# One order of pieces per engine in the joined projection and DeltaNet stage

## The chip, the cores and the metric

The kernel runs as one program on all 8 cores of one Trainium2 chip; all cores do work of the same shape on data of their own, and no core waits for another. The time is in device microseconds (us), of the slowest core. Three runs of the kernel before gave 1252.62, 1252.71 and 1255.59 us; the median is 1252.71.

## The reference

One decoder layer on 16 + 2048 rows of 1024 values. What matters here is its first half:

```python
u = rmsnorm(h, attn_pre_norm[l])
q_g, k_g, v_g, a_g, b_g, z_g, q_s, k_s, v_s = jnp.split(u @ w_in[l], split_idx, axis=-1)
# gated_deltanet: short causal conv + SiLU on q, k, v; chunks of C = 64 rows
A = jnp.where(strict, jnp.einsum("bhnid,bhnjd->bhnij", kb, kc) * decay, 0.0)
T = lax.linalg.triangular_solve(eye + A, eye, left_side=True, lower=True, unit_diagonal=True)
u = jnp.einsum("bhnij,bhnjd->bhnid", T, vc * bc[..., None])
def step(S, inp):
    v_new = u_n - jnp.einsum("bhcd,bhde->bhce", w_n, S)
    o = jnp.einsum("bhcd,bhde->bhce", qd_n, S) + jnp.einsum("bhcs,bhse->bhce", qk_n, v_new)
    S = S * gl_n[..., None, None] + jnp.einsum("bhcd,bhce->bhde", kd_n, v_new)
y_s = stick_breaking(q_s, k_s, v_s, sb_norm_w[l])
h = h + rmsnorm(mix, attn_post_norm[l])          # then the feed-forward half
```

The rows of one step of `lax.scan` need the state that the step before leaves, and the inverse T of their own chunk.

## The kernel before

The program has three stages: the joined stage (`project_and_delta`, all that changes), then `stick_breaking`, then `out_and_ffn`. Between the first two the normed rows u pass through DRAM (`u_d`): the joined stage stores them ("spills"), the second loads them.

The joined stage names its work in pieces and does each on one or more engines:

- **XL, X1, X2** of one tile of 128 rows: load (SyncE); square sum (ScalarE, L801), 1/rms (GpSimd, L652 and L655), times 1/rms and the norm's weight (VectorE, L986); eight transposes on TensorE (L1240), split in a high and a low part (ScalarE L812, VectorE L994). **WL, WS**: a weight tile is loaded and split (ScalarE L818, VectorE L1023 to L1032). **SPILL**: two stores of a whole block to `u_d` (L531).
- **P(b, i, h)**: the product of key block b (6 blocks, each of 2 or 3 row tiles and up to 388 columns) with weight tile i (9: one narrow, `ab`, 4 of k, 4 of v), in three shares h of 8 matmuls (L1226). **Q(n, h)**: the same for 12 short tiles of the last rows. A product takes one of 3 PSUM banks of a ring; ScalarE empties it (L765, L767). **CV**: three more taps of the convolution on VectorE (L977). **SIL**: tanh on ScalarE (L831), two operations on GpSimd (L632, L634), store to `proj` (L538).
- **FL, F1, MS** of row tile c (17): keys loaded (L553), k times k (TensorE L1295, L1298; ScalarE L866; VectorE L1096 to L1104; GpSimd L681 to L697), matrix stored (L559). The 17 tiles are in 4 batches. For a batch, **LB** loads all small 32x32 triangles, **U** inverts them on VectorE column by column (L965, L969, end L1113), **SI** stores them, **LX** loads a tile's inverses.
- **T1 to T5**: the tile's inverse of size 64 and what is made with it (T2 is L1321, T5 is L1339). **KS, SP**: the two halves of a step of the recurrence (TensorE L1350, VectorE L1125; TensorE L1362, VectorE L1136 after GpSimd L702). 34 steps, one after the other. Steps 29 to 34 also give output (V, O, D, OT: L1408 to L1434).

What sets the order: `schedule()` builds one list, `EVENTS`. A hand-written list gives the loads and products; every other piece goes in at the first tick at which its predecessors are far enough back, by lags that are written by hand (as `EASY`, `HARD`, `GROUPS_OF`). All five engines walk this one list (L500, L636, L793, L980, L1230), each doing its part of a piece. So on every engine the parts stand in the same order.

## Time and profile before

The table is of the profiled execution and its slowest core, 4.

| what | us |
|---|---|
| the profiled execution | 1254.27 |
| span of the slowest core (others from 1231.9) | 1252.5 |
| joined stage, to its last matmul | 624.1 |
| TensorE busy in the first 624 us | 465.93 |
| VectorE, ScalarE, GpSimd busy there | 355.90, 257.03, 266.95 |
| mean granted TensorE clock of the core | 0.906 |

How to read it: a row of a timeline gives the start, the length, the engine and line, output and inputs, and in brackets the idle time just before with what ended it ("<-DMA x" is a transfer into x, "<-DVEq" is VectorE's queue). A granted clock of 1 is TensorE at full speed. The execution with the profile took 1.6 us longer than the median of the three runs.

### The profile page before, as it was taken

Reading aid. Unit: us, or ns where it says so; the run is one execution under the profiler, and the core shown is the slowest. Engines: PE = TensorE matmul, PEld = TensorE weight load, DVE = VectorE, ACT = ScalarE, POOL = GpSimd, SP = SyncE. Lnnn points to the kernel's source line nnn. Section 1 sums busy time; section 2 is a strip of 40 time slices with the busy share of each in tenths; the row PEclk is TensorE's granted clock in tenths of the full one; section 3 lists DMA queues with packets and bytes.
Section 4 is the critical chain, followed back from the end, with each engine's and each line's share of the span. In section 5 each row is a group of like instructions: output and inputs, shape, how many; then the busy total and the mean of one; then the engine's idle time right before and its main releaser. Section 6 shows DMA issues by size and latency. Waiting matters only on the chain. (4 is left out here: it accounts for less than half of the span.)

```text
span 1252.5 us, 20573 instructions; the slowest of 8 cores (1231.9 to 1252.5 us)
## 1 busy us (share of the span) xinstructions
PE 1024.0 (82%) x7725; PEld 894.1 (71%) x7725; DVE 692.3 (55%) x1206; ACT 508.7 (41%) x1089; POOL 427.5 (34%) x613
## 2 busy tenths in 40 slices
PE   2769776698776886689748999999998398999996
PEld 2668666687665675576537878787876296999995
DVE  3645458354971984854224444444446147999742
ACT  3535231374333544245222232322322367666642
POOL 1456542644443445253102232222223003344300
PEclk9889887899997898679858999999999598999998
DMA  6653524246135333141067030301000372555551
GB/s 182 175 166 99 165 66 144 51 126 192 40 96 162 106 92 85 48 108 29 23 199 236 1 101 2 101 21 52 1 1 2 102 249 79 183 183 183 188 171 34
DMA packets 113122, 132.80 MB, mean 106 GB/s; under 512 B 34720, under 2 KB 96304, under 8 KB 113024
## 3 DMA queue, kind: packets, MB, share of 16 engines
q1 hardware_dynamic: 113024, 131.49, 34.9%
q8 instruction: 62, 1.02, 0.3%
q14 instruction: 36, 0.29, 0.1%
HBM read 100.11 MB, written 31.35 MB: 105 GB/s over the span
## 5 line engine op out<-in xcount | busy, mean ns | idle before, releaser
L1226 PE MATMUL g_ring<-g_u,g_left 128*128 128x388 f32 (+2 forms) x720 | 146.7, 357 | 18.6 <-ACT g_stage L767 18.6
L1226 PE MATMUL g_ring<-g_u,g_kept 128*128 128x388 f32 (+7 forms) x816 | 154.0, 340 | 8.2 <-DVE g_u L994 6.2
L1226 PEld LDWEIGHTS g_ring<-g_u,g_left 128*128 128x128 f32 x720 | 128.8, 209 | 25.2 <-ACT g_stage L767 20.8
L1226 PEld LDWEIGHTS g_ring<-g_u,g_kept 128*128 128x128 f32 x816 | 133.8, 209 | 13.7 <-DVE g_u L994 6.4
L1658 POOL TENSOR_TENSOR s_a_row<-s_a_row,s_c_row 128x768 f32<-128x768 f32 (+5 forms) x53 | 73.6, 1389 | 187.3 <-DVE s_c_row L1763 187.3
L2148 DVE TENSOR_TENSOR f_w_lo<-f_w_raw,f_w_hi 128x1024 fp32r<-128x1024 f32 (+1 forms) x76 | 96.4, 1268 | 43.4 <-ACT f_w_hi L2073 43.1
L1864 PE MATMUL s_acc<-s_w_hi,s_u 128*128 128x512 f32 x272 | 94.3, 418 | 18.4 <-DMA s_u<-u_d 16.6
L632 POOL TENSOR_SCALAR g_stage<-g_stage 128x384 f32<-128x384 f32 (+3 forms) x56 | 63.1, 1127 | 126.1 <-ACT g_stage L831 104.7
L2209 PE MATMUL f_b_acc<-f_u_lo,f_w_hi 128*128 128x258 f32 x352 | 100.2, 285 | 0.0
L2209 PE MATMUL f_b_acc<-f_u_hi,f_w_hi 128*128 128x258 f32 x352 | 100.0, 284 | 0.0
L2209 PE MATMUL f_b_acc<-f_u_hi,f_w_lo 128*128 128x258 f32 x352 | 99.6, 283 | 0.0
L977 DVE SCALAR_TENSOR_TENSOR g_out<-g_stage,g_conv_w,g_out 128x384 f32<-128x384 f32 (+2 forms) x144 | 93.2, 647 | 7.4 <-ACT g_stage L767 2.7
L1864 PE MATMUL s_acc<-s_u,s_w_hi 128*128 128x384 f32 (+2 forms) x384 | 92.2, 327 | 0.0
L2073 ACT CAST f_w_hi<-f_w_raw 128x1024 fp32r<-128x1024 f32 (+1 forms) x76 | 77.2, 1017 | 28.1 <-PE f_b_acc L2209 23.5
L1763 DVE TENSOR_TENSOR_SCAN s_c_row<-s_c_row,s_floor 128x385 f32<-128x385 f32 (+2 forms) x84 | 71.9, 895 | 13.7 <-POOL s_c_row L1645 12.6
L1864 PEld LDWEIGHTS s_acc<-s_w_hi,s_u 128*128 128x128 f32 x272 | 54.1, 199 | 33.9 <-DMA s_u<-u_d 16.8
L1783 DVE COPY s_a_t<-s_turned 128x768 f32<-128x768 f32 (+2 forms) x40 | 35.0, 876 | 77.3 <-PE s_turned L1901 77.3
L831 ACT ACTIVATE g_stage<-g_out 128x384 f32<-128x384 f32 (+2 forms) x48 | 23.5, 490 | 117.9 <-DVE g_out L977 117.8
L1864 PEld LDWEIGHTS s_acc<-s_u,s_w_hi 128*128 128x128 f32 x384 | 66.3, 191 | 3.5 <-issue 3.2
L2209 PEld LDWEIGHTS f_b_acc<-f_u_hi,f_w_lo 128*128 128x128 f32 x352 | 66.8, 190 | 0.0
L2209 PEld LDWEIGHTS f_b_acc<-f_u_hi,f_w_hi 128*128 128x128 f32 x352 | 66.7, 190 | 0.0
L2209 PEld LDWEIGHTS f_b_acc<-f_u_lo,f_w_hi 128*128 128x128 f32 x352 | 66.6, 189 | 0.0
(266 smaller groups left out, 2344.5 us busy)
## 6 DMA issues: line engine op xcount, KB each, us to landing
f_w_raw<-w_units SPq DMA_DIRECT2D x68, 512.0 KB, 4.3
u_d<-g_u SPq DMA_DIRECT2D x8, 1536.0 KB, 11.8
s_u<-u_d SPq DMA_DIRECT2D x8, 1536.0 KB, 10.7
g_x_in_t<-h SPq DMA_DIRECT2D x16, 512.0 KB, 4.5
g_region<-proj SPq DMA_DIRECT2D x32, 256.0 KB, 3.9
proj<-g_out SPq DMA_DIRECT2D x32, 192.0 KB, 1.9
g_x_in_t<-w_in SPq DMA_DIRECT2D x12, 512.0 KB, 4.0
g_region<-w_in SPq DMA_DIRECT2D x9, 512.0 KB, 6.8
```

What stands on the lines that cost most here:

```text
L632: nc.gpsimd.tensor_scalar(from_, from_, 1.0, None, ALU.add).then_inc(raised_ok, 1)
L831: nc.scalar.activation(stage[:, n % 2, 0:w], out[:, n % OS, 0:w], ACT.Tanh).then_inc(tanh_ok, 1)
L977: nc.vector.scalar_tensor_tensor(out=to, in0=src[:, HX - k:HX - k + wid], scalar=w[:, TAPS - k:TAPS - k + 1], in1=to, op0=ALU.mult, op1=AL ...
L1226: last = nc.tensor.matmul(to, weights(tile, wt)[:, k], u[:, p, b % 2, k, cols], start=(j == 0), stop=(j == len(parts) - 1))
L1658: nc.gpsimd.tensor_tensor(a_row[0:n, r, 0:heads, 0:w], a_row[0:n, r, 0:heads, 0:w], c_row[0:n, r, 0:heads, 1:w + 1], ALU.mult).then_inc(at ...
L1763: last = nc.vector.tensor_tensor_scan(out=line, data0=line, data1=limit[:, ::-1], initial=1.0, op0=ALU.mult, op1=ALU.max)
L1783: nc.vector.tensor_copy(dst, src).then_inc(ev_ok, 1)
L1864: last = nc.tensor.matmul(to, left[lt], right[rt], start=(k == 0 and x == 0), stop=(k == KT - 1 and x == 2))
L2073: nc.scalar.copy(w_hi[:, un % SPLIT, 0:n], w_raw[:, un % RAW, 0:n]).then_inc(wh_ok, 1)
L2148: nc.vector.tensor_tensor(w_lo[:, un % SPLIT, 0:n], w_raw[:, un % RAW, 0:n], w_hi[:, un % SPLIT, 0:n].bitcast(F32), ALU.subtract).then_inc ...
L2209: last = nc.tensor.matmul(result(r)[:, 0:n], w[:, s, k], right(k, v), start=(first and i == 0), stop=(final and i == len(parts) - 1))
```

## The change

`schedule()` now plays the stage through at build time. Each piece is a chain of parts, each with an engine and a duration from a table (`TAKES`); each engine takes, whenever it is free, the startable part of the highest rank (`RANK`). What comes out is one order per engine, `ORDER[engine]`, and each engine walks its own. With it go these edits:

- Batches of row tiles (0,6), (6,11), (11,14), (14,17) become (0,3), (3,9), (9,14), (14,17). The inversion is cut in 16 pairs of columns, X2 in halves with one ring bank each, and the output tile's piece FO in three.
- The rows are scaled on ScalarE by 1/rms and then on GpSimd by the weight (new piece XS); VectorE's operation L986 is gone. Three more slots hold loaded rows, borrowed from tiles that are not yet used.
- The spill is by row tile and part: 34 stores of up to 512 KB, each put where the plan has the transfer queue nearly empty, in place of 12 stores of a block.
- Weight tile `ab` is loaded, split and multiplied with 16 columns of 128. The taps are loaded early, with the constants. The clearing of `front_k` and the stores of `proj` are pieces of their own (ZF, SO).

```diff
-    BATCHES = [(0, 6), (6, 11), (11, 14), (14, NC)]
+    BATCHES = [(0,3),(3,9),(9,14),(14,NC)]
-    GROUPS_OF = [2, 2, 2, 4]
+    PAIRS = (COLUMNS + 1) // 2
+    SPARE = 3
-    EASY, HARD = 13, 23
+        TAKES = {
+            "WS": [("ACT", 1.1), ("DVE", 1.2)], "X1": [("ACT", 1.3), ("POOL", 1.2)], "XS": [("ACT", 1.1), ("POOL", 2.5)],
...
+        RANK = {
+            "PE": "KS SP V O T5 T3 T2 T4 T1 A1 A3 F1 FO QN2 OT X2 P",
+            "DVE": "KS SP V TO A1 A2 A3 F1 D QN2 FO OT H X2 U CV CVQ WS",
+            "ACT": "T4 T5 T1 T3 T2 O F1 A3 A2 FO P X2 SIL SILQ XS X1 WS",
+            "POOL": "SE O F1 A2 TR TRO FO QN1 QN2 C C2 ZF ZC ZO P SIL SILQ XS X1",
+            "SP": "LX LB SI LC FL MS SO C XL WL C2 ST SPILL"}
...
-            add(("SPILL", b), (("X2", BLOCKS[b][1] - 1), 1))
+        for t in range(NT):
+            for part in range(2):
+                add(("SPILL", t, part), ("X2", t, 1))
...
+            if what[0] == "SPILL" and dma > now + 1.0:
+                return False
...
+                for line in by_engine[engine]:
+                    k = line[2]
+                    what = lines[line][heads_[line]]
+                    if not startable(what, k):
+                        continue
+                    parts = takes(what)
+                    end = now + parts[k][1]
+                    free[engine] = end
+                    if not order[engine] or order[engine][-1] != what:
+                        order[engine].append(what)
...
-    EVENTS = schedule()
+    ORDER = schedule()
+    EVENTS = ORDER["PE"]
...
-            for ev in EVENTS:
+            for ev in ORDER["SP"]:
...
-                    sp.dma_start(w_raw[:, i % 4], w_in[i]).then_inc(w_in_ok[i % 4], 16)
+                    m = slice(0, 4 * GH if i == AB else P)
+                    sp.dma_start(w_raw[:, i % 4, :, m], w_in[i, :, :, m]).then_inc(w_in_ok[i % 4], 16)
...
-                    sp.wait_ge(ul_ok, 2 * BLOCKS[b][1])
-                    for part in range(2):
-                        sp.dma_start(u_d[part, :, :, start_of(b):start_of(b) + w],
-                                     u[:, part, b % 2, :, HX:HX + w].bitcast(F32)).then_inc(spilled[b % 2], 16)
+                    t, part = a
+                    sp.wait_ge(ul_ok, 2 * t + 2)
+                    sp.dma_start(u_d[part, :, :, r0:r0 + n], u[:, part, b % 2, :, tile_cols(t)[0]].bitcast(F32))\
+                      .then_inc(spilled[b % 2], 16)
...
+                elif kind == "XS":
+                    pool.wait_ge(scaled_ok, t + 1)
+                    nc.gpsimd.tensor_tensor(x_slot(t)[0:n], x_slot(t)[0:n], w_row[0:n], ALU.mult).then_inc(u_ok, 1)
...
+                elif kind == "XS":
+                    act.wait_ge(rstd_ok, t + 1)
+                    nc.scalar.activation(x_slot(t)[0:n], x_slot(t)[0:n], ACT.Copy, scale=rstd_x[0:n, t:t + 1])\
+                      .then_inc(scaled_ok, 1)
...
-                if kind == "X1":
-                    dve.wait_ge(rstd_ok, t + 1)
-                    nc.vector.scalar_tensor_tensor(out=x_in_t[0:n, t % 2], in0=x_in_t[0:n, t % 2], scalar=rstd_x[0:n, t:t + 1],
-                                                   in1=w_row[0:n], op0=ALU.mult, op1=ALU.mult).then_inc(u_ok, 1)
```

Three places of the engines' orders follow. The rows give the line, the operation, output and inputs, the shape, and how many in a row.

The first is TensorE around the first T2 of the stage, which needs the first batch's inverse. L1226 (after: L1394) is a product, L1321 (L1488) is T2, L1295 and L1298 (L1462, L1465) are F1, L1330 (L1497) is T3. Before:

```order
L1226 MATMUL g_ring<-g_u,g_left 128x388 x24
L1321 MATMUL g_b_m<-g_x,g_m_low 32x32 x8
L1295 MATMUL g_b_m<-g_front_k 64x64 x8
L1298 MATMUL g_b_m<-g_g_tri,g_half_later 128x256
L1226 MATMUL g_ring<-g_u,g_kept 128x256 x10
L1330 MATMUL g_b_m<-g_y,g_u 32x32 x8
```

After (L1407 is a transpose of X2):

```order
L1407 MATMUL g_ring<-g_ident,g_x_in_t 128x128 x12
L1394 MATMUL g_ring<-g_u,g_left 128x388 x96
L1394 MATMUL g_ring<-g_u,g_kept 16x256 x16
L1394 MATMUL g_ring<-g_u,g_kept 128x260 x24
L1462 MATMUL g_b_m<-g_front_k 64x64 x8
L1465 MATMUL g_b_m<-g_g_tri,g_half_later 128x256
L1407 MATMUL g_ring<-g_ident,g_x_in_t 128x128 x4
L1488 MATMUL g_b_m<-g_x,g_m_low 32x32 x8
```

The first T2 now has 664 product matmuls ahead of it, and had 624; the product of `ab` (16x256) has 16 rows out. The third F1, which ends the first batch now, has 320 ahead, and had 200; the fourteenth 1200, and had 1032; all products are 1536 in both.

The second is VectorE where the third inversion has ended and the fourth begins. L977 is the convolution, L1125 and L1136 (L1293, L1304) are the two halves of a step, L1032 (L1201) is a split of a short weight tile, L965 and L969 (L1142, L1146) one column of the inversion. Before:

```order
L977 SCALAR_TENSOR_TENSOR g_out<-g_stage,g_conv_w,g_out 128x384 x3
L1125 SCALAR_TENSOR_TENSOR g_r<-g_b_r,g_e_cum,g_v_scaled 128x128 x2
L1032 TENSOR_TENSOR g_kept<-g_x_in_t,g_kept 128x1024
L1136 TENSOR_TENSOR g_state<-g_state_e,g_b_s 128x512
L977 SCALAR_TENSOR_TENSOR g_q<-g_stage,g_conv_w,g_q 128x264 x3
L1125 SCALAR_TENSOR_TENSOR g_r<-g_b_r,g_e_cum,g_v_scaled 128x128 x2
L1032 TENSOR_TENSOR g_kept<-g_x_in_t,g_kept 128x1024
```

After:

```order
L1281 COPY g_blk<-g_inv 80x1024
L1201 TENSOR_TENSOR g_kept<-g_x_in_t,g_kept 128x1024 x3
L1304 TENSOR_TENSOR g_state<-g_state_e,g_b_s 128x512
L1142 TENSOR_TENSOR g_outer<-g_blk,g_inv 48x31
L1146 TENSOR_TENSOR g_inv<-g_inv,g_outer 48x31
L1142 TENSOR_TENSOR g_outer<-g_blk,g_inv 48x60
L1146 TENSOR_TENSOR g_inv<-g_inv,g_outer 48x30x2
L1293 SCALAR_TENSOR_TENSOR g_r<-g_b_r,g_e_cum,g_v_scaled 128x128 x2
```

The third inversion (now five row tiles, the copy of 80 rows ends it) has no step between its columns, and step 18's second half stands behind it; the fourth has one or two pairs of columns between the halves of eight steps.

The third is TensorE near the end of the products. L1350 (L1517) and L1362 (L1529) are the halves of a step, L1305 and L1312 (L1472, L1479) are T1 and T4's transposes, L1339 (L1506) is T5. Before:

```order
L1362 MATMUL g_b_s<-g_r,g_region 128x128 x4
L1339 MATMUL g_b_t<-g_kd,g_x 64x128 x8
L1226 MATMUL g_ring<-g_u,g_kept 128x268 x8
L1350 MATMUL g_b_r<-g_state,g_region 64x128 x4
L1305 MATMUL g_b_t<-g_ident,g_region 128x128 x4
L1330 MATMUL g_b_m<-g_y,g_u 32x32 x8
L1226 MATMUL g_ring<-g_u,g_kept 128x268 x16
L1362 MATMUL g_b_s<-g_r,g_region 128x128 x4
```

After:

```order
L1394 MATMUL g_ring<-g_u,g_kept 128x264 x8
L1529 MATMUL g_b_s<-g_r,g_region 128x128 x4
L1497 MATMUL g_b_m<-g_y,g_u 32x32 x8
L1472 MATMUL g_b_t<-g_ident,g_region 128x128 x4
L1517 MATMUL g_b_r<-g_state,g_region 64x128 x4
L1479 MATMUL g_b_t<-g_ident,g_region 128x128 x4
L1529 MATMUL g_b_s<-g_r,g_region 128x128 x4
L1488 MATMUL g_b_m<-g_x,g_m_low 32x32 x8
```

The last product stood among the steps past the T2 of row tile 14, which had 1400 product matmuls ahead; now the last stands behind step 18's first half, and steps 19 to 34 have none between them.

## Rows read from the trace of the kernel before

**Rows 1.** Timeline of TensorE (start, length, group): first products, first matmul of the next stage.

```profile
28.47 4.62 PE L1226 MATMUL g_ring<-g_u,g_kept 128*128 128x272 f32 x24 [1.66 <-DVEq L1000]
...
640.69 0.79 PE L1864 MATMUL s_acc<-s_w_hi,s_u 128*128 128x512 f32 x1 [16.62 <-DMA s_u<-u_d]
```

**Rows 2.** Busy us by stretch: length, PE, PEld, DVE, ACT, POOL; PEclk, DMA, GB/s.

```profile
235.00:297.00 62.00, 55.44 (x637) 48.22 (x636) 32.47 (x68) 39.19 (x117) 29.47 (x46) 0.99 0.46 125
...
391.00:481.00 90.00, 72.72 (x680) 61.28 (x677) 62.79 (x132) 43.52 (x121) 41.53 (x52) 0.93 0.31 84
481.00:556.00 75.00, 57.23 (x488) 48.51 (x487) 52.35 (x113) 30.12 (x84) 31.33 (x34) 0.74 0.29 78
556.00:624.00 68.00, 60.76 (x568) 45.11 (x566) 23.32 (x56) 27.58 (x92) 18.05 (x29) 0.96 0.12 35
sum 624.00, PE 465.93 PEld 404.03 DVE 355.90 ACT 257.03 POOL 266.95; mean PE 58.24 PEld 50.50 DVE 44.49 ACT 32.13 POOL 33.37
```

**Rows 3.** Timeline of TensorE: F1 at L1295, first T2 at L1321.

```profile
87.84 1.12 PE L1295 MATMUL g_b_m<-g_front_k 128*64 128x64 f32 x16 [6.03 <-DMA g_front_k<-proj]
...
231.79 0.64 PE L1321 MATMUL g_b_m<-g_x,g_m_low 32*32 32x32 f32 x16 [6.74 <-DMA g_x<-inverse]
...
386.77 1.12 PE L1295 MATMUL g_b_m<-g_front_k 128*64 128x64 f32 x16 [14.74 <-DMA g_front_k<-proj]
...
469.35 0.63 PE L1295 MATMUL g_b_m<-g_front_k 128*64 128x64 f32 x16
...
556.39 0.44 PE L1321 MATMUL g_b_m<-g_x,g_m_low 32*32 32x32 f32 x16
```

**Rows 4.** Waits to 640 us: what for, total, times, longest.

```profile
PE g_b_m L1295 <- DMA g_front_k<-proj: 32.3, 4, 14.7
...
PE g_ring L1226 <- ACT g_stage L767: 19.0, 9, 4.6
```

**Rows 5.** Groups by line and form to 640 us: busy, mean ns, idle before.

```profile
L986 DVE SCALAR_TENSOR_TENSOR g_x_in_t<-g_x_in_t,g_rstd_x,g_w_row 128x1024 f32<-128x1024 f32 x16 | 21.4, 1339 | 44.8 <-POOL g_rstd_x L655 44.8
...
L710 POOL TENSOR_TENSOR g_q_sq<-g_q 128x1056 f32<-128x1056 f32 x1 | 2.0, 1951 | 0.0
...
L801 ACT ACTIVATE g_junk_x<-g_x_in_t 128x1024 bf16<-128x1024 f32 x16 | 16.9, 1056 | 11.6 <-DMA g_x_in_t<-h 11.5
```

**Rows 6.** Stretches of the third and fourth inversion, VectorE's work on `g_inv` alone.

```profile
409.00:459.30 50.30, 26.64 (x63) 0.93 0.32 91
500.00:539.60 39.60, 23.67 (x63) 0.66 0.22 67
```

**Rows 7.** Timeline of TensorE: KS at L1350, without and beside the last inversion.

```profile
502.84 1.12 PE L1350 MATMUL g_b_r<-g_state,g_region 128*64 128x128 f32 x8 [3.93 <-DVE g_state L1136]
...
513.42 0.66 PE L1350 MATMUL g_b_r<-g_state,g_region 128*64 128x128 f32 x8
...
587.66 0.66 PE L1350 MATMUL g_b_r<-g_state,g_region 128*64 128x128 f32 x8
...
593.76 0.66 PE L1350 MATMUL g_b_r<-g_state,g_region 128*64 128x128 f32 x8 [0.65 <-DVE g_state L1136]
```

**Rows 8.** DMA issues: KB each, median us to landing.

```profile
u_d<-g_u SPq DMA_DIRECT2D x8, 1536.0 KB, 11.8
...
g_x_in_t<-h SPq DMA_DIRECT2D x16, 512.0 KB, 4.5
```

**Rows 9.** Timeline of SyncE: a spill and the load of keys behind it.

```profile
372.49 1.24 SPq L531 DMA_DIRECT2D u_d<-g_u  x2
373.89 1.33 SPq L553 DMA_DIRECT2D g_front_k<-proj  x1
```

**Rows 10.** Timeline of VectorE: three taps alone, and beside GpSimd.

```profile
363.52 1.92 DVE L977 SCALAR_TENSOR_TENSOR g_out<-g_stage,g_conv_w,g_out 128x384 f32<-128x384 f32 x3
...
410.49 2.57 DVE L977 SCALAR_TENSOR_TENSOR g_out<-g_stage,g_conv_w,g_out 128x384 f32<-128x384 f32 x3
```

**Rows 11.** Timeline of GpSimd at that place.

```profile
410.71 1.29 POOL L702 TENSOR_TENSOR g_state_e<-g_state,g_e_last 128x512 f32<-128x512 f32 x1 [0.92 <-DVE g_state L1136]
```

More of the change, by code:

```diff
@@ L134, in batch_of, with columns_of @@
         return next(i for i, (c0, c1) in enumerate(BATCHES) if c0 <= c < c1)
[L136 to L138 removed]
+    def columns_of(n):
+        return range(2 * n, min(2 * n + 2, COLUMNS))
     def lanes(s):
@@ new lines, in schedule, with share_time, takes @@
+        RANK = {
[5 rows of a table added]
+        RANK = {engine: {kind: n for n, kind in enumerate(kinds.split())} for engine, kinds in RANK.items()}
+        def share_time(what):
+            w = width(what[1]) + HX if what[0] == "P" else QW + HX
+            per = 2 if what[0] == "P" and what[2] == AB else 3
+            return KT * per / SHARES * max(0.11, 0.00046 * w)
+        def takes(what):
+            kind = what[0]
+            if kind in ("P", "Q"):
+                after = TAKES[kind] + ([("POOL", 2.0)] if kind == "Q" and SHORT_TILES[what[1]][0] == "z" else [])
+                return [("PE", share_time(what))] + (after if what[-1] == SHARES - 1 else [])
+            if kind == "FO":
+                return ([("PE", 0.8), ("ACT", 0.5)], [("PE", 0.8), ("ACT", 0.9), ("POOL", 1.0)], [("PE", 0.4), ("DVE", 1.0)])[what[2]]
+            if kind == "U":
+                return [("DVE", sum(COLS[j] for j in columns_of(what[2])) + (1.2 if COLUMNS - 1 in columns_of(what[2]) else 0.0))]
+            return TAKES[kind]
@@ new lines, in schedule @@
+        for b in range(NBK):
+            add(("H", b), b and ("X2", BLOCKS[b - 1][1] - 1, 1), b >= 2 and ("P", b - 2, NL - 1, last_share),
+                *[("SPILL", t_, part) for t_ in (tiles_in(b - 2) if b >= 2 else ()) for part in range(2)])
+        for b, i in convs:
+            add(("CV", b, i), ("P", b, i, last_share))
+        for n in range(NS):
+            if SHORT_TILES[n][0] == "q":
+                add(("CVQ", n), ("Q", n, last_share))
+        for b, i in convs:
+            add(("SIL", b, i), ("CV", b, i))
+            add(("SO", b, i), ("SIL", b, i))
@@ new lines, in schedule @@
+        lines = {}
+        for what in work + queue:
+            for k, (engine, _) in enumerate(takes(what)):
+                if engine not in ("DMA", "LAG"):
+                    lines.setdefault((engine, "P" if what[0] == "Q" else what[0], k), []).append(what)
+        heads_ = {line: 0 for line in lines}
+        by_engine = {engine: sorted((line for line in lines if line[0] == engine), key=lambda line: RANK[engine][line[1]])
+                     for engine in RANK}
+        order = {engine: [] for engine in RANK}
@@ L472, in taps, with spilled_by @@
             return conv_w[:, {"q": 0, "k": GH, "v": 2 * GH}[kind] + i, :]
+        def spilled_by(b):
+            return 32 * sum(len(tiles_in(n)) for n in range(b % 2, b, 2))
         def stored_of(slot, n):
@@ L613, in _ @@
             for b in range(2):
-                sp.wait_ge(spilled[b], 32 * sum(n % 2 == b for n in range(NBK)))
+                sp.wait_ge(spilled[b], spilled_by(NBK + (NBK + b) % 2))
             sp.wait_ge(y_stored, 16)
@@ L1387, in _ @@
-                    wait_bank("FO", c, 1)
-                    for p in halves:
-                        last = nc.tensor.matmul(bank("FO", c, 1)[:, p * GH * H:(p + 1) * GH * H], half_ones[:, p],
-                                                g_tri[:, slot].rearrange("p h k -> p (h k)"), start=True, stop=True)
-                    last.then_inc(gx_ps, 1)
-                    wait_bank("FO", c, 2)
-                    pe.wait_ge(silu_ok, len(CONVS) + GH)
-                    pe.wait_ge(k_in[c % KR], 16 * (c // KR) + 16)
```

552 lines of the change are left out of this document (320 added, 232 removed), and 7 rows, old and new, of the table TAKES.

## The prediction

> **What bounds the kernel now.** I read the busy time by stretch first, then TensorE's timeline at the pieces that other pieces wait for, then the waits, then the stretches of VectorE's inversions.
>
> The joined stage ends at 640.69 - 16.62 = 624.1 us [rows 1]; what comes behind is not changed, so each microsecond of the stage is one of the program. TensorE is busy 465.9 of these 624 us and no other engine over 356 [rows 2]. So no engine is the bound from end to end; TensorE is the fullest and stands idle for 158 us. Where: before its first product at 28.5 [rows 1]; four times before an F1 whose keys had not landed, 32.3 us in all, 14.7 the longest; nine times before a product whose PSUM bank ScalarE had not emptied, 19.0 [rows 4]; and 6.7 before the first T2, which waits for the first inverse [rows 3]. In the last 68 us TensorE is busy 60.8 [rows 2]: products had been left over to that place, and stand among the last steps.
>
> Beside TensorE there is a chain: the last F1 of a batch, the store and load of its triangles, the inversion, the store and load of the inverses, T2 to T5, the steps. The inversion takes 50.3 and 39.6 us for the third and the fourth batch, of which VectorE works on it 26.6 and 23.7 [rows 6]. From the end of the fourth (539.6) to its first T2 (556.4) are 16.8 us [rows 3, 6]. From the third batch's last F1 (386.8) to its inversion (409.0) are 22.2 [rows 3, 6].
>
> **The change, part by part.**
>
> *Start.* The first two scalings on VectorE (1.34 us each, behind a wait for GpSimd [rows 5]) go, and the `ab` weight is one eighth of the bytes. In their place come a ScalarE copy (1.06 by the square sum of the same size) and a GpSimd product. The one two-input row of GpSimd with that width is 1.95 for 1056 values [rows 5], so 1.9 for 1024: each row tile is ready 1.06 + 1.9 - 1.34 = 1.6 us later than by VectorE. I take the first product at 21 (bounds 18 and 30): it gains by the small weight and by `C` ahead of the row loads, and that is my choice more than a sum. Gain 7.5.
>
> *To the first T2.* The first batch is 3 tiles and not 6. Its last F1 stands behind 320 product matmuls, and the first T2 behind 664, where it was 624. The 40 more cost 40 x 4.62/24 = 8 us by the first product's row [rows 1]. Off go the start's 7.5, the 6.7 before T2 (the inverse is early now), and the three shorter waits for keys, 32.3 - 14.7 = 17.6. So T2 at 231.8 + 8 - 7.5 - 6.7 - 17.6 = 208. From there on TensorE has steps to fill in whenever a product waits.
>
> *To the 14th F1, which ends the third batch as before.* It stood behind 1032 product matmuls at 386.8, and the 17th F1 behind 1240 at 469.4 [rows 3]. Now it stands behind 1200; at the pace between those rows that is 386.8 + 168/208 x 82.6 = 453.5. Off go all key waits (32.3), 6.7 and 7.5, and half of the waits for banks (9.5 of 19.0 [rows 4], since ScalarE's order now puts the emptying before everything but T and F1; the half is my choice, the bounds are 0 and 19). Added are about five more steps ahead of it, at 1.4 us of TensorE each: 7. It comes at 453.5 - 32.3 - 6.7 - 7.5 - 9.5 + 7 = 404.5. A test of that number: TensorE's work ahead of F1 was 465.9 - 72.7 - 57.2 - 60.8 = 275.2 us to 391 [rows 2]; with 168 x 0.19 = 32 and 7 it is 314, in 404.5 - 21 = 383.5 us a fill of 0.82, where before it was 275.2/(391 - 28.5) = 0.76, and from 391 to 481 was 72.7/90 = 0.81 [rows 2].
>
> *Third inversion to its first T2.* Start 22 + 3 us after F1 (two more convolutions stand ahead of it on VectorE): 429. No step stands between its columns now, but four short convolutions, six weight splits and one F1: 26.6 + 4 x 1.9 x 264/384 + 6 x 1.4 + 1.3, with some 4 for waits on ScalarE: 46, against 50.3. End 475, and 14 to T2: 489. The products say the same: 312 x 0.19 = 59 of them and some 25 us of other work behind 404.5. Both ways end at 489.
>
> *The bare steps.* From 495 on the steps stand without products. Eight lie beside the fourth inversion. There two steps were 513.4 - 502.8 = 10.6 apart with products between, and without inversion 593.8 - 587.7 = 6.1 [rows 7]. I take 6 each for eight, since VectorE has 23.7 + 8 x 1.4 = 35 us to do there: end of the inversion about 538, first T2 of the last batch 15 later, 553, against 556.4 [rows 3].
>
> *The tail.* Before, 67.7 us lie from that T2 to the end. The products that stood there (1536 - 1400 = 136) are 136 x 0.19 = 26 us of TensorE; the steps alone are 4 to the first, five of 7 (6.1 plus an output part), 12 for the last output: 51, 17 less. Stage end 553 + 51 = 604, gain 20.
>
> *Spills.* 34 stores, in place of 12. Before, a load of keys was issued right behind a spill [rows 9], and its F1 waited 14.7 [rows 3, 4]; a spill takes 11.8 to land [rows 8]. That is the wait that I let go. By the row of a 512 KB load (4.5 [rows 8]) three of the new stores cost 13.5 where one old one cost 11.8: 1.7 x 8 = 14 us more on queues that are busy a third of the time [rows 2]; cover is the slack of the spill itself, needed only two blocks later. If that cover goes, X2 of a block waits, at most 3 to 4 us each for four blocks. The Trainium skill, "DMA: Bandwidth & Descriptors", section "Rules for kernel authors", speaks against it: largest rate with 1 MiB and more in each transfer. By that rule the keys would wait as long as before, and the sum would be up to 32 worse; the case of it is the third rival's.
>
> *Not priced.* X2 in halves, FO in three, ZF, ZC, early taps: each moves parts under a microsecond between engines that are half idle. GpSimd gets 17 x 1.9 = 32 us more on 267 of 624; ScalarE 17 x 1.06 = 18 on 257 [rows 2].
>
> **The sum.** 1254.3 for the profiled execution, less 20 is 1234; the median of the runs is 1.6 below the profiled one: 1233.
>
> **The rivals.**
>
> *Dense (about 1202).* With one order per engine TensorE runs at the fill of its best stretch, 55.4/62 = 0.89 [rows 2]. Then the 14th F1 comes at 21 + 314/0.89 = 374, 30 earlier. The chain behind follows, and the time is 1233 - 31 = 1202. For it: most waits that are named in the rows are for order, not for an engine. Against it: the best stretch had nothing but small matmuls to hand, and the third inversion is then held by products (1512 ahead of T2), which takes some back.
>
> *The last batches late (about 1263), slower.* Its place is the 14th F1. All rests on it: behind it no product is left beside the steps, so what TensorE loses ahead cannot be caught up by work in the tail, while before it could be. If the fill stays at the old 0.76, F1 comes at 21 + 314/0.76 = 434, 30 later, and the time is 1263. It decides from F1 later than 404 + 20 = 424. For it: durations in the table are fixed, and a busy stretch stretches them. The bare steps add to it: with idle between, TensorE's eight matmuls took 1.12 where they took 0.66, and the stretch's granted clock is 0.74, which lies between its levels of 1.2 and 2.4 GHz [rows 2, 7]. Against: the four waits for keys have a cause that the new order takes away.
>
> *GpSimd and VectorE slow each other (about 1249).* Three taps took 1.92 alone and 2.57 beside a GpSimd product of 1.29 [rows 10, 11]: 0.65 per 1.29, a half. With 32 us more of GpSimd that is up to 16 us of VectorE, if all of it lies beside VectorE's work on the path: 1233 + 16 = 1249. Against it stand the 21.4 us that leave VectorE [rows 5]. The Trainium skill, "GPSIMD Engine Reference", section "1. Specifications", says that GpSimd shares its SBUF interfaces with VectorE, and that they collide where VectorE's instruction has two inputs there. The rows agree with the direction. By that rule the move from one engine to the other brings nothing, and the gain would have to come from order alone.
>
> *The change doesn't do what it says.* The transfer queue isn't where the plan has it, and keys still land behind spills: this is the slower case again with 32.3 us back.
>
> **Chances.** The forecast 0.42 (own range 1217 to 1247), dense 0.24, last batches late 0.20, GpSimd against VectorE 0.14. About 0.3%, 3.8 us, is what a measurement of this kernel can tell from no change. Faster: 0.42 less 0.02, all of dense, and 0.06 of the fourth: 0.70. Slower: 0.18 of the third case and 0.02 of the fourth: 0.20. The rest is 0.10. The bounds of the range: below, the dense case with the start at 18 and all bank waits gone, 1193; above, the late case, 1263.
>
> **What would show it.** First product near 21; no idle of over 3 us before L1295's successor L1462; the first T2 near 208, the 14th F1 near 404, the third inversion 46 long, the T2 of tile 9 near 489 and of tile 14 near 553; last matmul near 604. VectorE's taps near 1.92 for three say that GpSimd costs nothing. I am wrong if F1 comes after 424, if eight steps beside the fourth inversion take over 60, or if later stages, which have the same instructions, change by over 3 us.

## The result: 53 us faster, where 20 were forecast

The changed kernel takes 1200.2 us (median of 4 runs, 1196.7 to 1207.0), the kernel before 1253.6 in the same comparison. The ratio is 0.958, with a 95% interval of 0.953 to 0.962. The forecast was 1233, and its range 1193 to 1263 holds the time; but the gain is more than double the forecast. The nearest case is the rival "dense", priced at 1202; its time came true and its fill did not, as the section on the prediction says.

The profiled execution took 1207.0 us. The line on the span of the page after:

```profile
span 1204.5 us, 20642 instructions; the slowest of 8 cores (1180.5 to 1204.5 us)
```

TensorE's timeline of the changed kernel at the places that answer to [rows 1, 3, 7] (start, length, group, idle before): the first products, the third and the 14th F1 (L1462), T2 (L1488) of tiles 0, 9 and 14, the last matmul of the stage, the first of the next.

```profile
24.36 6.43 PE L1394 MATMUL g_ring<-g_u,g_kept 128*16 128x272 f32 x32 [2.73 <-DVEq L1169]
...
103.52 0.69 PE L1462 MATMUL g_b_m<-g_front_k 128*64 128x64 f32 x16
...
199.32 0.44 PE L1488 MATMUL g_b_m<-g_x,g_m_low 32*32 32x32 f32 x16
...
380.01 0.69 PE L1462 MATMUL g_b_m<-g_front_k 128*64 128x64 f32 x16
...
459.81 0.64 PE L1488 MATMUL g_b_m<-g_x,g_m_low 32*32 32x32 f32 x16 [2.31 <-DMA g_x<-inverse]
...
517.30 0.44 PE L1488 MATMUL g_b_m<-g_x,g_m_low 32*32 32x32 f32 x16
...
572.64 0.47 PE L1605 MATMUL g_ring<-g_ident,g_o 64*128 64x64 f32 x2 [2.47 <-DVE g_o L1360]
...
592.52 0.80 PE L2035 MATMUL s_acc<-s_w_hi,s_u 128*128 128x512 f32 x1 [19.41 <-DMA s_u<-u_d]
```

The stage ends at 573.1, where it was 624.1: 51.0 us. The rest of the program takes 631.4 where it was 628.4, most of it the wait for `s_u`, 19.4 where it was 16.6. Together that is 48.0, the difference of the two spans.

| anchor | before | forecast | after |
|---|---|---|---|
| first product | 28.5 | 21 | 24.4 |
| first T2 | 231.8 | 208 | 199.3 |
| 14th F1 | 386.8 | 404.5 | 380.0 |
| T2 of tile 9 (of the last big batch) | - | 489 | 459.8 |
| T2 of tile 14 | 556.4 | 553 | 517.3 |
| end of stage | 624.1 | 604 | 573.1 |

These are the profiled cores, 4 before and 2 after. Over all eight cores the end of the stage has a median of 623.0 before and 572.6 after, and the 14th F1 384.9 and 380.5, so these anchors hold. The start doesn't: the first product comes between 24.4 and 28.8 before and between 23.9 and 27.9 after, with medians of 26.5 and 24.5. The 4.1 us of the table are 2 us by the medians.

Busy time by stretch between these anchors; first the kernel before, from its first product to its first T2 and to its 14th F1 (columns: stretch, length, PE, PEld, DVE, ACT, POOL, granted clock, DMA share, GB/s):

```profile
28.50:231.80 203.30, 147.15 (x882) 137.83 (x882) 116.96 (x225) 75.05 (x172) 98.79 (x145) 0.86 0.46 134
231.80:386.80 155.00, 118.89 (x1094) 103.52 (x1094) 91.85 (x197) 70.63 (x201) 71.99 (x100) 0.92 0.43 117
```

The changed kernel, same columns, five stretches:

```profile
24.40:199.30 174.90, 140.37 (x906) 128.94 (x906) 118.39 (x212) 85.07 (x180) 123.14 (x139) 0.89 0.53 138
199.30:380.00 180.70, 160.09 (x1411) 138.74 (x1410) 114.35 (x233) 98.91 (x265) 110.95 (x135) 0.89 0.54 139
380.00:459.80 79.80, 61.64 (x515) 55.80 (x514) 62.39 (x120) 29.84 (x70) 52.31 (x66) 0.93 0.36 97
459.80:517.30 57.50, 46.97 (x504) 36.73 (x504) 39.19 (x98) 27.57 (x92) 12.64 (x14) 0.77 0.31 68
517.30:573.10 55.80, 46.78 (x398) 29.39 (x396) 18.00 (x50) 19.42 (x75) 11.76 (x19) 0.72 0.09 17
```

From first product to 14th F1 TensorE did 300.5 us of work in 355.6, a fill of 0.845; before it was 266.0 in 358.3, 0.743. The same length of time now holds 34 us more of work, and most of it is products that stood behind that F1 before. TensorE's waits in the changed kernel to 560 us (what for, total, times, longest):

```profile
PE g_ring L1407 <- ACT g_stage L936: 30.9, 7, 10.2
PE g_ring L1407 <- POOL g_x_in_t L820: 15.9, 3, 11.7
PE g_ring L1394 <- DVE g_kept L1201: 15.9, 5, 5.0
PE g_ring L1394 <- ACT g_stage L936: 13.3, 5, 6.8
```

In the kernel before the transposes of the rows waited for a bank too, in a row that stands beside those of [rows 4]:

```profile
PE g_ring L1240 <- ACT g_stage L767: 7.3, 2, 3.8
```

The third and the fourth inversion on VectorE (first and last row of each, as in [rows 6]):

```profile
404.24 0.18 DVE L1142 TENSOR_TENSOR g_outer<-g_blk,g_inv 80x31 f32<-80x31 f32 x1
...
449.00 1.13 DVE L1281 COPY g_blk<-g_inv 80x1024 f32<-80x1024 f32 x1
...
469.67 0.18 DVE L1142 TENSOR_TENSOR g_outer<-g_blk,g_inv 48x31 f32<-48x31 f32 x1
...
505.43 1.03 DVE L1281 COPY g_blk<-g_inv 48x1024 f32<-48x1024 f32 x1
```

No wait for `g_front_k` is left of the 32.3 us of [rows 4]. The waits of products for banks fell from 19.0 [rows 4] to 13.3, by 5.7 where I had taken off 9.5. Those of transposes rose from 7.3 to 30.9, so that both together are 44.2 where they were 26.3. X2 in halves, which the prediction left without a price, is one of the things that differ there; no run takes it back alone.

### The profile page after: what moved, and what is told of

Same layout as the page of the kernel before. It is cut to its first block and busy times, and to the rows that moved or that the text cites. A ratio compares the mean times of both kernels' runs of the same rounds, so it can differ in the third digit from the quotient of the medians.

```text
span 1204.5 us, 20642 instructions; the slowest of 8 cores (1180.5 to 1204.5 us)
## 1 busy us (share of the span) xinstructions
PE 1015.0 (84%) x7725; PEld 880.4 (73%) x7725; DVE 697.8 (58%) x1189; ACT 526.2 (44%) x1106; POOL 483.5 (40%) x630
## 5 line engine op out<-in xcount | busy, mean ns | idle before, releaser
L1394 PE MATMUL g_ring<-g_u,g_kept 128*128 128x388 f32 (+7 forms) x816 | 142.2, 334 | 23.0 <-DVE g_kept L1201 15.9
L1394 PEld LDWEIGHTS g_ring<-g_u,g_kept 128*128 128x128 f32 (+1 forms) x816 | 125.3, 194 | 32.9 <-issue 20.3
L1394 PE MATMUL g_ring<-g_u,g_left 128*128 128x388 f32 (+2 forms) x720 | 129.7, 336 | 13.1 <-ACT g_stage L936 11.9
L1394 PEld LDWEIGHTS g_ring<-g_u,g_left 128*128 128x128 f32 x720 | 119.8, 197 | 16.4 <-ACT g_stage L936 13.1
L1154 DVE SCALAR_TENSOR_TENSOR g_out<-g_stage,g_conv_w,g_out 128x384 f32<-128x384 f32 (+2 forms) x144 | 108.8, 758 | 35.8 <-ACT g_stage L936 32.2
L2035 PE MATMUL s_acc<-s_w_hi,s_u 128*128 128x512 f32 x272 | 91.2, 405 | 22.8 <-DMA s_u<-u_d 19.4
L867 POOL TENSOR_TENSOR g_state_e<-g_state,g_e_last 128x512 f32<-128x512 f32 x33 | 36.9, 1120 | 87.2 <-DVE g_state L1304 86.5
L2380 PEld LDWEIGHTS f_b_acc<-f_u_lo,f_w_hi 128*128 128x128 f32 x352 | 66.7, 189 | 0.1
```

The lines of the kernel that those rows point to most:

```text
L867: nc.gpsimd.tensor_tensor(state_e[:], state[:, s % 2], e_last[:, s].rearrange("p g q -> p (g q)").unsqueeze(2).to_broadcast([P, GH, P]), A ...
L1154: nc.vector.scalar_tensor_tensor(out=to, in0=src[:, HX - k:HX - k + wid], scalar=w[:, TAPS - k:TAPS - k + 1], in1=to, op0=ALU.mult, op1=AL ...
L1394: last = nc.tensor.matmul(to, weights(tile, wt)[:, k, 0:m], u[:, p, b % 2, k, cols], start=(j == 0), stop=(j == len(parts) - 1))
L2035: last = nc.tensor.matmul(to, left[lt], right[rt], start=(k == 0 and x == 0), stop=(k == KT - 1 and x == 2))
L2380: last = nc.tensor.matmul(result(r)[:, 0:n], w[:, s, k], right(k, v), start=(first and i == 0), stop=(final and i == len(parts) - 1))
```

## The experiments

Each ratio is to the kernel before, in the runs of the same chip, with its 95% interval. Where a kernel's plan is made anew by its edit, the order changes in many places; how much that alone moves the time is measured first.

**The plan made anew by itself.** `a13_table_cv` changes one number, `"CV": [("DVE", 2.0)]` to 2.1; `a14_dve_table_cv` does the same in `a3_scale_dve` (below).

> The changed kernel (0.958) with one number of the duration table changed: the convolution planned at 2.1 us in place of 2.0 (measured in the changed kernel: 3 x 0.80). It shows how far the time moves when the plan is made anew by itself. If the plan is robust, 0.955 to 0.961; if small differences of a plan are chance, anything from 0.945 to 0.97, and then differences of that size between replanned kernels tell nothing of their edit.

> The same single number changed in a3_scale_dve (0.928). Robust: 0.925 to 0.931. Chance: 0.918 to 0.94. If the gain of scaling on VectorE is real and not a lucky plan, it stays below 0.945 either way, and below a13_table_cv by at least 0.015.

Measured: 0.951 (0.948 to 0.953) against 0.958, and 0.936 (0.932 to 0.939) against 0.928. One went down by 0.007, one up by 0.007. These are two tries only, but they are enough to say that a difference of under 0.01 between two kernels with plans of their own says nothing of the edit. The two stay 0.015 apart.

**Own orders.** `a1_one_list` sorts the orders of all engines but TensorE by the planned start of a piece's last part, so that four engines walk one list; `a9_act_common` does it for ScalarE alone.

```diff
+        for engine in order:
+            if engine != "PE":                      # a9: if engine == "ACT"
+                order[engine].sort(key=lambda piece: last_start[piece])
         return order
```

> The changed kernel, but SyncE, ScalarE, VectorE and GpSimd all walk one common list of pieces (sorted by the planned start of a piece's last part); TensorE keeps its order. Before is 1253, the changed kernel 1200. Theory A (the engines' own orders bring most of the gain): TensorE's fill ahead of the 14th F1 falls from 0.88 back towards 0.76, that F1 comes at 410 to 430 in place of 380, the kernel takes 1225 to 1250. Theory B (the gain is the freed key loads, the earlier start and the batches, and own orders are worth little): 1200 to 1210, F1 at 380 to 388.

> The changed kernel (0.958 of before), with ScalarE alone on the common order of a1_one_list (0.986); the four other engines keep their own. If it is mostly ScalarE's place (it empties the PSUM banks), the ratio is 0.975 to 0.99. If the loss of the common list is spread over the engines, it is 0.960 to 0.970.

Measured: 0.986 (0.982 to 0.990) and 0.973 (0.970 to 0.976). The common list gives back 0.028 of the 0.042, ScalarE alone 0.015, which lies between the two ranges given for it. The plan isn't made anew here: TensorE's order is the same in all three kernels. GpSimd's order, too, comes out of the sort as it was, so only ScalarE, VectorE and SyncE changed theirs.

On the profiled cores the 14th F1 comes at 415.3 and 393.9, the stage ends at 617.1 and 598.5. But those of `a1_one_list` are the times of a core that was granted a clock of 0.871, where the profiled core of the changed kernel had 0.905. By the medians of the eight cores F1 comes at 404.8 and 390.6 against 380.5, below theory A's 410 to 430, and the stage ends at 596.5 and 582.3 against 572.6; the median span is 1221.9 against 1195.8, which gives back 26 us, 0.021. So the own orders of these engines bring half to two thirds of the 0.042, in this plan. Where it waits in `a1_one_list`, to 560 us:

```profile
PE g_ring L1413 <- POOL g_x_in_t L826: 30.7, 6, 21.7
PE g_ring L1413 <- ACT g_stage L942: 24.1, 6, 9.9
PE g_ring L1400 <- DVE g_kept L1207: 17.1, 6, 3.7
PE g_ring L1400 <- ACT g_stage L942: 10.4, 4, 6.8
```

The transposes wait 30.7 for scaled rows, 15.9 in the changed kernel. The first product comes at 32.8 to 34.6 on the eight cores, a median of 34.0 against 24.5, so nine to ten of the 24 us that the stage loses by the medians lie at the start. This is one way to make a common list, and another may lose less.

**The waits for keys alone.** `b1_spill_later` is the kernel before; only SyncE's order changes.

```diff
-            add(("SPILL", b), (("X2", BLOCKS[b][1] - 1), 1))
+            add(("SPILL", b), (("X2", BLOCKS[b][1] - 1), 1), *([(("FL", BLOCKS[b][0] - 1), 1)] if b else []))
```

> The kernel before with one edit: the spill of a block is put behind the load of the last keys of the block before it. Theory B: of the 32.3 us that TensorE waits for keys some 20 to 28 go, and come off the time: 1225 to 1233. Theory A: the waits go, but other waits of the common list (banks, rows to transpose) take their place: 1243 to 1252.

Measured: 1.019 (1.016 to 1.022), slower. Both ranges missed. The waits for keys did go, from 32.3 to 6.3. TensorE's timeline at the second batch of F1, the first T2 and the 14th F1:

```profile
152.19 1.12 PE L1295 MATMUL g_b_m<-g_front_k 128*64 128x64 f32 x16 [3.80 <-DVEq L1099]
...
245.34 0.64 PE L1321 MATMUL g_b_m<-g_x,g_m_low 32*32 32x32 f32 x16 [12.44 <-DMA g_x<-inverse]
...
390.36 1.12 PE L1295 MATMUL g_b_m<-g_front_k 128*64 128x64 f32 x16 [3.44 <-DMA g_front_k<-proj]
```

and SyncE's at the first T2:

```profile
235.77 1.30 SPq L531 DMA_DIRECT2D u_d<-g_u  x2
237.17 5.37 SPq L601 DMA_DIRECT2D g_x<-inverse  x4
```

The spill now stands ahead of the inverse: its loads are issued behind it, and the first T2 waits 12.4 us and not 6.7. A load that TensorE waits for was swapped for another. That is 5.7 us, and not the whole loss: by the medians of the eight cores the first T2 comes 18 us later than before, and so does the end of the stage. Two more waits stand before the first T2:

```profile
PE g_b_m L1277 <- ACT g_ab_rows L753: 12.4, 2, 6.5
PE g_b_m L1295 <- DVEq L1099: 11.9, 3, 4.9
```

The first was not there before, the second was 1.2. So theory A had the mechanism, other waits in place of those for keys, and had their size too small. Why these two grew is open. A bulk store has to go where no urgent load is near, not merely behind a certain one.

**The spills' size and hold.** `a4_block_spills` undoes both, `a12_spills_unheld` only the hold (two lines, `if what[0] == "SPILL" and dma > now + 1.0: return False`, left out).

> The changed kernel with spills of a whole block and part again (12 stores, not held back for an idle queue in the plan). Theory B (freed key loads carry the gain): waits of TensorE for key loads come back, up to 30 us, and the kernel takes 1215 to 1230. Theory A (own orders carry it): what TensorE waits for is filled with products, 1200 to 1208.

> The changed kernel (0.958) with spills by row tile as there, but not held for an empty queue in the plan. a4_block_spills lost 0.0066 with both parts undone. If the hold is what counts, 0.962 to 0.968; if the small size is, 0.956 to 0.960.

Measured: 0.965 (0.960 to 0.969) and 0.961 (0.955 to 0.967); the first is 1209 us by the ratio, just above theory A's range. Both lie inside the chance of a new plan. With whole blocks the wait for keys did not come back either; TensorE's largest in that kernel are for banks and rows. In `a1_one_list` it did not either. So neither the size of the stores nor the hold is needed to end the 32.3 us of waits for keys, and neither are SyncE's own orders. What is left is where the plan puts the spills and the key loads; that is argued, and no run shows it alone.

**GpSimd.** `a3_scale_dve` puts the scaling back on VectorE in one operation; `c1_product_dve` leaves the factor 1/rms on ScalarE and moves only the product with the weight from GpSimd to VectorE. The rows show `a3_scale_dve`; `c1_product_dve` has a `tensor_tensor` with `w_row` on VectorE there.

```diff
-            "XS": [("ACT", 1.1), ("POOL", 2.5)],
+            "XS": [("DVE", 1.3)],                   # c1: [("ACT", 1.1), ("DVE", 1.3)]
-                    nc.gpsimd.tensor_tensor(x_slot(t)[0:n], x_slot(t)[0:n], w_row[0:n], ALU.mult).then_inc(u_ok, 1)
+                    nc.vector.scalar_tensor_tensor(out=x_slot(t)[0:n], in0=x_slot(t)[0:n], scalar=rstd_x[0:n, t:t + 1],
+                                                   in1=w_row[0:n], op0=ALU.mult, op1=ALU.mult).then_inc(u_ok, 1)
```

> The changed kernel with the rows scaled on VectorE in one operation again, as before, in place of ScalarE and GpSimd. In the changed kernel GpSimd's product takes 2.56 us and not the 1.9 that I had forecast, and VectorE's three taps rose from 0.69 to 0.76 each on average. If the two engines slow each other on the path, this kernel is 5 to 15 us faster (1185 to 1195). If VectorE's free time matters more, it is 5 to 10 us slower (1205 to 1210). If neither is on the path, 1197 to 1203.

> The changed kernel, scaling by 1/rms on ScalarE as in the change, but the product with the weight on VectorE in place of GpSimd; planned with VectorE's 1.3 us. Theory L with ScalarE as the cause: near the changed kernel, 0.95 to 0.96. Theories C and Q: near a3_scale_dve, 0.928 to 0.938, since GpSimd is relieved and VectorE has one operation of 1.3 us per row tile as there.

Measured: 0.928 (0.926 to 0.930), 1170.2 us, and 0.934 (0.930 to 0.938). Undoing this part of the change makes it 0.030 faster, 37 us by the ratio, and far more than I had expected. Part of that can be the luck of two plans: with the one number of the table changed in both, the difference is 0.951 - 0.936 = 0.015, 19 us. So this part costs 19 to 37 us. `a3_scale_dve` and `c1_product_dve` are within the chance of a plan of each other, so ScalarE's part isn't shown to cost anything. TensorE's fill in `a3_scale_dve` from first product to 14th F1:

```profile
19.10:189.20 170.10, 149.62 (x926) 138.14 (x926) 121.19 (x225) 75.75 (x172) 100.52 (x129) 0.86 0.55 137
189.20:352.80 163.60, 147.29 (x1273) 127.09 (x1274) 109.00 (x225) 88.19 (x240) 91.60 (x127) 0.84 0.60 155
```

That is 296.9 in 333.7, 0.890. To tell the queue of GpSimd from a quarrel with VectorE, two kernels add idle work to `a3_scale_dve`, with all orders as they are there. Behind each 1/rms stand four operations, read by nobody:

```diff
+                        nc.gpsimd.tensor_tensor(spare_row[:], w_row[:, 0:256], w_row[:, 256:512], ALU.mult)      # d1
+                        nc.gpsimd.tensor_scalar(spare_row[:, 0:208], w_row[:, 0:208], 0.5, None, ALU.mult)       # d2
```

> The kernel with the scaling on VectorE (a3_scale_dve, 0.928 of the kernel before, 1170 us), same orders on all engines, plus idle work on GpSimd: behind each row tile's 1/rms four products with two inputs of 256 columns (some 2.2 us in all, a little less than the scaling that was taken away), read by nobody. Theory C (such products and VectorE slow each other): most of the 37 us come back, ratio 0.945 to 0.96. Theory Q (GpSimd's own queue comes late for its other parts, whatever it does): the same ratio here and in d2_one_input, each 0.94 to 0.96. Theory L (the scaling in two steps delays the row tiles, or ScalarE is full): no change, 0.926 to 0.931.

> As d1_two_inputs, but the idle work on GpSimd has one input: four times a product of 208 columns with a constant, about as long in all. Theory C: no change against a3_scale_dve, 0.926 to 0.932, and clearly below d1_two_inputs. Theory Q: as d1_two_inputs. Theory L: no change.

Measured: 0.957 (0.954 to 0.960) and 0.952 (0.948 to 0.956). The group of the long taps in `a3_scale_dve` itself (busy us, mean ns, idle before):

```profile
L1141 DVE SCALAR_TENSOR_TENSOR g_out<-g_stage,g_conv_w,g_out 128x384 f32<-128x384 f32 x96 | 66.8, 698 | 13.0 <-ACT g_stage L929 10.4
```

The long taps and the idle work, first with two inputs:

```profile
L1149 DVE SCALAR_TENSOR_TENSOR g_out<-g_stage,g_conv_w,g_out 128x384 f32<-128x384 f32 x96 | 67.8, 708 | 18.0 <-ACT g_stage L937 15.5
...
L821 POOL TENSOR_TENSOR g_spare_row<-g_w_row 128x256 bf16<-128x256 f32 x68 | 66.0, 971 | 4.0
```

then with one:

```profile
L1149 DVE SCALAR_TENSOR_TENSOR g_out<-g_stage,g_conv_w,g_out 128x384 f32<-128x384 f32 x96 | 64.4, 673 | 20.3 <-ACT g_stage L937 17.7
...
L821 POOL TENSOR_SCALAR g_spare_row<-g_w_row 128x208 bf16<-128x208 f32 x68 | 61.7, 908 | 4.2
```

The idle work came out longer than planned, 66 and 62 us. It costs 0.029 and 0.024, some 36 and 30 us: about half a microsecond for each on GpSimd, with either kind. The joined stage as a whole, in the same columns as the stretches above, for the changed kernel, `a3_scale_dve`, and the idle work with two inputs and with one:

```profile
0.00:573.10 573.10, 461.06 (x3754) 393.60 (x3754) 361.62 (x720) 274.58 (x703) 323.68 (x395) 0.87 0.45 116
0.00:540.90 540.90, 460.58 (x3754) 397.07 (x3754) 362.32 (x738) 257.21 (x686) 279.54 (x378) 0.87 0.49 123
0.00:574.70 574.70, 457.64 (x3754) 391.63 (x3754) 378.79 (x737) 257.11 (x686) 339.04 (x446) 0.87 0.48 116
0.00:573.40 573.40, 466.68 (x3754) 398.42 (x3754) 363.22 (x737) 257.66 (x686) 334.32 (x446) 0.85 0.46 116
```

The work with one input leaves VectorE's time as it was, 363.2 and 362.3, and still costs 0.024. So GpSimd's own queue alone has a price, and theory Q holds for it: GpSimd is half idle by its share, and its time is on the path all the same, since rms, taps' SiLU, F1 and the state's decay pass through it one after another. The work with two inputs makes VectorE 16.5 us longer, which is theory C's mechanism, but it costs only 0.005 more, with intervals that touch; what these 16.5 us cost beyond the queue isn't resolved here.

For the change itself both stand. The 17 products take 43.5 us on GpSimd; at half a microsecond for each that is some 22 us (an estimate from these two runs), inside the 19 to 37. And VectorE, without the 22.1 us of scaling that `a3_scale_dve` has, is at 361.6 where it would be at 340.2: the products make its other work 21 us longer, half of their own time. So the queue is enough to explain the lower end, and how much of the rest is theory C's is neither shown nor excluded. One limit more: the orders of `a3_scale_dve` were planned without the idle work, while the change's product stands in its plan, and work that a plan knows of may cost less.

`e2_raise_act` takes more from GpSimd: 1 + tanh is made on ScalarE.

```diff
-                nc.gpsimd.tensor_scalar(from_, from_, 1.0, None, ALU.add).then_inc(raised_ok, 1)
+                nc.scalar.activation(stage[:, slot % 2, 0:w], stage[:, slot % 2, 0:w], ACT.Copy, bias=1.0).then_inc(raised_ok, 1)
```

> a3_scale_dve with one more operation taken from GpSimd: the sum 1 + tanh of each of 56 products is made on ScalarE (about 0.5 us each) and not on GpSimd (1.26 us); the plan's durations follow. Theory Q (every microsecond on GpSimd costs about half a one, as the idle work of 62 to 66 us cost 30 to 37): 60 us less give 15 to 25 us, ratio 0.908 to 0.916. If GpSimd is no longer the queue that others wait for: 0.926 to 0.932, or above, as ScalarE has 28 us more.

Measured: 0.920 (0.917 to 0.924), 1156.1 us, the fastest kernel of this study. It is 0.008 below `a3_scale_dve`, some 10 us where 15 to 25 were expected, and outside both ranges. That alone is no more than a new plan can do; the sign agrees with theory Q, its size isn't settled.

**Parts whose effect stayed near the chance of a plan.** Old batches in the changed kernel and in `a3_scale_dve`, two row slots in place of five there and in `e2_raise_act`, the full `ab` tile in the changed kernel:

```diff
-    BATCHES = [(0,3),(3,9),(9,14),(14,NC)]
+    BATCHES = [(0, 6), (6, 11), (11, 14), (14, NC)]      # a2, a7
-    SPARE = 3
+    SPARE = 0                                            # a8, e3
-                    m = slice(0, 4 * GH if i == AB else P)
+                    m = slice(0, P)                      # a11
```

> The changed kernel with the batches of before, (0,6), (6,11), (11,14), (14,17). The changed kernel is at 0.958. If the small first batch brings its steps early and so fills TensorE, this one is at 0.975 to 0.99, with the first T2 at 230 or later in place of 199. If the order per engine fills TensorE anyway, it is within 0.005 of the changed kernel.

> Two steps together: the rows scaled on VectorE (0.928) and the batches of before (a2_old_batches: 0.948 against 0.958 of the changed kernel). If both gains add, 0.918 to 0.922; if the batches only helped because GpSimd was late, 0.926 to 0.932, or slower.

> a3_scale_dve with two slots for loaded rows, as before, in place of five. If the early loads of rows make part of the gain, the first product and the third F1 come later (over 25 and over 95 us in place of 19 and 89) and the ratio is 0.934 to 0.945; if not, 0.926 to 0.932.

> Three edits on the changed kernel: rows scaled on VectorE, 1 + tanh on ScalarE (e2_raise_act, 0.920), and two slots for loaded rows instead of five (worth 0.0045 in a8_dve_no_spare). If they add: 0.913 to 0.918. If the slots only mattered with GpSimd or VectorE late: 0.918 to 0.922.

> The changed kernel (0.958) with the ab tile loaded, converted and multiplied with all 128 columns, as before. If the narrow tile makes the early start, the first product comes 2 to 4 us later and the ratio is 0.960 to 0.964; by the matmuls themselves nothing changes (128 of them, each as long by its moving columns).

Measured, in that order: 0.948 (0.946 to 0.951), 0.937 (0.932 to 0.943), 0.924 (0.921 to 0.926), 0.932 (0.926 to 0.937), 0.954 (0.947 to 0.960). Against their base kernels these are -0.010, +0.009, -0.005, +0.011 and -0.004. Four of the five ratios lie outside every range given for them; only `a7_dve_old_batches`, "or slower", doesn't. The same edit has opposite signs on two bases, for the batches and for the slots. So none is shown to help or to harm. With old batches the first T2 did come at 241.2, as expected, and the kernel was not slower: an early first inverse isn't worth time by itself. In `a8_dve_no_spare` the first product came at 25.2 and not at 19.1, as expected, but the third F1 at 88.0 and not over 95, and the stage ended earlier all the same. `a11_full_ab` isn't a new plan: the table was left alone, and all orders are those of the changed kernel. Its interval overlaps that kernel's, so the narrow tile has no effect that can be told; its first product comes 2 us later by the medians of the eight cores, 26.4 against 24.5.

## Why the prediction was wrong

- **What bounds the kernel: right.** TensorE's idle time in the joined stage and the wait for key loads; the later stages changed by 3 us.
- **Start: 3.4 us short.** 24.4, not 21, and the gain of 7.5 is 2 to 4. My term for a row tile's extra 1.6 us held 1.9 us for GpSimd's product; it took 2.56. The row that I priced it by [rows 5] is the square of one tile, not a product of two, and the change's product never took less than 2.33 us, even where it had 16 rows. With the scaling on VectorE the first product came at 19.1 (19.1 to 21.7 on the eight cores).
- **First T2: 9 us too late.** 199.3 against 208. From first product to first T2 TensorE's idle time fell by 21.6 us, from 56.1 to 34.5, where I had taken off 24.3. But its work fell too, from 147.2 to 140.4, where I had added 8 for the 40 products: the 360 products on `g_left` alone took 74.3 us before and 64.3 after, with a granted clock of 0.86 and 0.89 in the two stretches. So the waits were priced well enough, and the work wasn't.
- **The 14th F1: the step that failed.** I put the 168 products that moved ahead of it at the pace between two F1 of the kernel before, 82.6/208 = 0.40 us each, 66.7 us. That pace holds all the waits and steps of its stretch. A product put where TensorE stood idle costs its own time, 0.19 by [rows 1], 32 us, the price that I used for the other 40 products in the step before. With it the same sum is 386.8 + 32 - 32.3 - 6.7 - 7.5 - 9.5 + 7 = 370, and the trace shows 380.0. The three parts of the miss of 24.5 can be read from the stretches: from first product to F1 my sum added 66.7 + 7 = 73.7 for products and steps where the work grew by 34.5 us, which is 39.2 too much; the idle time fell by 37.2, from 92.3 to 55.1, and not by 32.3 + 6.7 + 9.5 = 48.5, which is 11.3 too little; and the start is the other 3.4. So TensorE's waits fell by less than the ones that I had named, as new ones came, and the error lies in the price of the products. The 7 for about five more steps was too high as well: by the two orders 12 first and 11 second halves stood ahead of that F1, and 14 and 14 stand there now. The check that I put beside it, a fill of 0.82, hid the error, as it divided by my own 404.5; its work of 314 us was too high, the trace shows 300.5 us from the first product on. What `a1_one_list` adds is that half to two thirds of the gain need the own orders, which had no term of their own in my sum.
- **Behind F1: the forecast 5 and 6.5 us too long.** 79.8 to the T2 of tile 9 (84.5 forecast), 57.5 to that of tile 14 (64). The third inversion is 45.9 long (46 forecast), the fourth 36.8 (43, from 495 to 538). Beside the fourth lie seven first and six second halves of steps, not eight steps as the section on the change and the prediction have it; 36.8 for six and a half is 5.7 each, so the price of 6 held and the count didn't.
- **Tail: the forecast 5 us too short.** 55.8 against 51; the clock granted was 0.72 there and 0.96 before [rows 2].
- **Spills: right in what they end, wrong in why.** The waits for keys went. The size that I gave as the reason isn't needed: with whole blocks they did not come back. `b1_spill_later` shows what a spill ahead of an urgent load costs instead. The Trainium skill, "DMA: Bandwidth & Descriptors", section "Rules for kernel authors", wants 1 MiB and more in a transfer for the largest rate. The landing times agree in direction: three stores of 512 KB at 5.3 us each are 15.9, one of 1536 KB in `a4_block_spills` takes 12.0. The time of the kernel shows no cost of it either way.
- **GpSimd: priced far too low.** I gave the 32 us added to it (43.5 by the trace) a cost of nothing, covered by its idle time. Undoing it gives 19 to 37 us, and the rest of the change paid that. So two errors of opposite sign met: with GpSimd's part priced so and the rest as it was, the forecast would have been between a gain of 1 us and a loss of 17. That the forecast wasn't further off on the one side or the other is luck. The rival had the right suspect, and its mechanism is there: it priced up to half of GpSimd's time onto VectorE, and VectorE's other work is 21 us longer than in `a3_scale_dve`, half of 43.5; the long taps rose from 0.69 us to 0.80. What it lacked is GpSimd's own queue, which the idle work with one input shows to cost as much without making VectorE longer.
- **The dense rival: near in time, partly by luck.** It put F1 at 21 + 314/0.89 = 374 and the time at 1202. The fill of 0.89 was not reached, it was 0.845, and the work was 300.5 and not 314: 24.4 + 300.5/0.845 = 380. The two errors nearly cancel. What I held against it, that products would then hold back the T2 of tile 9, did not come: that T2 waited 2.3 us for its inverse. The fill of 0.89 was reached in `a3_scale_dve`, where GpSimd has less to do.

The changed kernel's groups of the long taps and of the product moved to GpSimd (busy us, mean ns, idle before):

```profile
L1154 DVE SCALAR_TENSOR_TENSOR g_out<-g_stage,g_conv_w,g_out 128x384 f32<-128x384 f32 x96 | 76.8, 802 | 21.9 <-ACT g_stage L936 19.6
...
L820 POOL TENSOR_TENSOR g_x_in_t<-g_x_in_t,g_w_row 128x1024 f32<-128x1024 f32 x13 | 33.2, 2556 | 2.7 <-ACT g_x_in_t L976 2.7
```

## What to carry to other kernels

Work moved to where its engine stood idle costs its own duration, not the average pace of the stretch around it; a pace between two landmarks already holds the waits that the change removes. Check work and idle time of a stretch each by itself: a fill that is worked out from the forecast's own end can't contradict it. An engine with half its time idle is not free to take more, if most chains pass through it: add idle work to it, with all orders fixed, and read the slope, which is that of work the plan did not know of. Look at all cores before a landmark of one is compared: the first product differs by 4 us between cores of one kernel. And when a build-time plan is remade by every edit, change one harmless number of its table first: here that moved the time by 0.7% either way, and no smaller difference could be given to an edit.

## What was not expected of the hardware

GpSimd's product of two inputs over 1024 columns took 2.56 us in the mean of 13 in the changed kernel; the shortest, with 16 rows in place of 128, still took 2.33. The square of one tile over 1056 columns took 1.95 before [rows 5]. The same square took 1.95 to 2.11 in 13 of the 19 kernels of this case and 3.04 to 3.14 in the other six, in one execution of each. A product of 256 columns took 0.97 in the mean, and one of 208 with a constant 0.91. So narrow operations cost more for each column: four of 256 together took 3.9 us, against 2.56 for one of 1024.

The Trainium skill, "GPSIMD Engine Reference", section "1. Specifications", says that GpSimd's SBUF interfaces are shared with VectorE, with contention where VectorE's instruction has two SBUF inputs. The traces agree in direction: VectorE's work other than the scaling is 361.6 us in the changed kernel and 340.2 in `a3_scale_dve`, and VectorE's whole time is 378.8 beside the idle work with two inputs and 363.2 beside that with one. The long taps alone don't show it with the idle work: 0.71 and 0.67 us, where they take 0.70 without.
